# Splitting the first group's output and query products by tile, with five weight blocks kept in other buffers

## What was changed

Of the first group's eight output blocks the first two still serve both tiles. The other six are done for the first tile alone; the second tile's turns at them (steps `o1`) follow later, between the first tile's query steps and in slots 0 and 1. Query units q0 and q1 go by tile; q2 and q3 are put from slot 5 on instead of slot 1. Five weight blocks (the last four output blocks and the second query block) don't pass through the ring of three: they are loaded once, earlier, into `scores[:, 1]` and slots 0 to 7 of `v_ring`, and stay until both tiles have used them. The loads of the residual rows, the gain row and the keys are issued sooner.

```diff
+KEPT_BLOCKS = (U_O + 4, U_O + 5, U_O + 6, U_O + 7, U_Q + 1)
 def o_steps(g):
+    if g == 0:
+        return [("o", g, c, part) for c, part in o_order(g)[:2]]
     return [("o", g, c, part) for c, part in o_order(g)]
+def own_o(t, *parts):
+    return [("o1", t, c, part) for c, part in parts or o_order(0)[2:]]
 def front_steps(g):
...
-        out += turned[0] + o[2:4] + turned[1] + o[4:] + [("n2", 0, 1)]
+        out += turned[0] + own_o(0) + [("n2", 0, 1)]
...
-def first_queries():
-    turned, product = ([[(kind, t, half) for half in range(2)] for t in tiles_of(0)] for kind in ("n2_t", "p1"))
-    keyed = [[("q_t", t, 0), ("q_s", t, 0)] for t in tiles_of(0)]
-    return turned[0] + [("n2", 1, 1)] + product[0] + turned[1] + keyed[0] + product[1] + keyed[1]
+def query_of(t, u):
+    return [("p1", t, u, half) for half in range(2)], [("q_t", t, u), ("q_s", t, u)]
+def turned_norm(t):
+    return [("n2_t", t, half) for half in range(2)]
+def first_tile():
+    first, first_keys = query_of(0, 0)
+    second, second_keys = query_of(0, 1)
+    tops = [[("top", k, i) for i in range(6)] for k in range(2)]
+    out = [("y_t", "b", 1, half) for half in range(2)] + own_o(1, (1, 0)) + turned_norm(0)
+    out += first + [("un", 0)] + first_keys + tops[0] + [("g_exp", 0)] + tops[1] + [("g_norm", 0)]
+    out += own_o(1, (1, 1), (0, 2)) + second[:1] + own_o(1, (0, 3)) + second[1:]
+    return out + second_keys[:1] + own_o(1, (1, 2)) + second_keys[1:] + [("g_exp", 1)]
+def second_tile():
+    first, first_keys = query_of(1, 0)
+    second, second_keys = query_of(1, 1)
+    return [own_o(1, (1, 3)), [("n2", 1, 1)] + turned_norm(1) + first, first_keys[:1] + second[:1] + first_keys[1:],
+            second[1:], second_keys]
 def before_slots():
-    tops = [[("top", k, i) for i in range(6)] + [("g_exp", k)] for k in range(2)]
-    return (front_steps(0) + first_queries() + tops[0] + query_steps(0, [1])
-            + [("un", 0)] + tops[1] + [("g_norm", 0)])
+    return front_steps(0) + first_tile()
 def beside_slots():
...
     late = query_steps(0, [2, 3])
+    for n, steps in enumerate(second_tile()):
+        for step in steps:
+            put(n, step)
     for i, step in enumerate(late):
-        put(1 + 9 * i // len(late), step)
+        put(5 + 6 * i // len(late), step)
...
+        in_ring = [u for u in range(GROUPS * UNITS) if u not in KEPT_BLOCKS]
+        self.turn_of = {u: n for n, u in enumerate(in_ring)}
+        homes = [self.scores[:, 1]] + [self.v_ring[:, at:at + 2, :] for at in (6, 0, 2, 4)]
+        self.kept_block = {u: pieces(home) for u, home in zip(KEPT_BLOCKS, homes)}
...
+        elif step == ("y_n", 0):
+            before_out(0)
+            load_kept(U_O + 4)
+            load_kept(U_O + 5)
+        elif step == ("b_diag", 0, 1):
+            filled(step)
+            load_kept(U_O + 6)
+        elif step == ("b_diag", 1, 1):
+            filled(step)
+            load_kept(U_O + 7)
+        elif step == ("b_n", 1, 1):
+            sp.wait_ge(k.bn_full, 2)
+            load_kept(U_Q + 1)
...
+    def own_part(t, c, part):
+        w = block(0, U_O + o_order(0).index((c, part)))
+        if c == 0:
+            copied(("y_t", "b", t, part - 2))
+        ps, filled = again(("o", 0, c, t)) if part else open_(("o", 0, c, t))
+        for j in range(WCH):
+            last = mm(ps, k.yT[:, k.o_chunks[part] + j, cols(t)], w[:, j, :], start=(part == 0 and j == 0), stop=(part == 3 and j == WCH - 1))
+        if part == 3:
+            last.then_inc(filled, 1)
+        elif frees_block("o1", t, c, part):
+            last.then_inc(k.w_free, 1)
```

More of the change, by code:

```diff
@@ L414, in plan_banks @@
         if kind == "p1":
-            t, half = at
+            t, u, half = at
             if half == 0:
-                plan.take(("p", 0, "q0", t), pool, 1, 1, hold=True)
+                plan.take(("p", 0, f"q{u}", t), pool, 1, 1, hold=True)
             else:
-                plan.release(("p", 0, "q0", t))
+                plan.release(("p", 0, f"q{u}", t))
         elif kind == "p":
@@ L435, in plan_banks @@
                     plan.release(("z", t, u))
+        elif kind == "o1":
+            t, c, part = at
+            if part == 0:
+                plan.take(("o", 0, c, t), range(4), 1, 1, hold=True)
+            elif part == 3:
+                plan.release(("o", 0, c, t))
         elif kind == "o":
@@ L439, in plan_banks @@
                 if part == 0:
-                    plan.take(("o", g, c, lt), pool, 1, 1, hold=True)
+                    plan.take(("o", g, c, lt), pool if g else range(4), 1, 1, hold=True)
             for lt in range(GT):
@@ L467, in plan_banks, with frees_block @@
     return plan, at_acc, at_un
+def frees_block(kind, t, c, part):
+    return t == GT - 1 and (part == 0 if kind == "p1" else c == 1 and part < 2)
 def ordinals(program, *kinds):
@@ L487, in __init__ @@
         self.root_no = ordinals(program, "root")
-        self.half_no = {st: n for n, st in enumerate(st for st in program if (st[0] == "p" and st[3] == 0) or st == ("p1", GT - 1, 0) or (st[0] == "o" and st[3] < 3) or (st[0] == "zh" and st[3] == 0))}
+        self.half_no = {st: n for n, st in enumerate(st for st in program if (st[0] == "p" and st[3] == 0) or (st[0] in ("p1", "o1") and frees_block(*st)) or (st[0] == "o" and st[3] < 3) or (st[0] == "zh" and st[3] == 0))}
         self.ps = ctx.enter_context(nc.psum_tensor("ps", [P, 8, 512], F32))
@@ L636, in __init__ @@
         self.o_chunks = [0, 12, 4, 8]
+        in_ring = [u for u in range(GROUPS * UNITS) if u not in KEPT_BLOCKS]
+        self.turn_of = {u: n for n, u in enumerate(in_ring)}
+        self.in_ring = in_ring
+        pieces = lambda ap: ap.rearrange("p b n -> p (b n)").rearrange("p (c n) -> p c n", n=UNIT)
+        homes = [self.scores[:, 1]] + [self.v_ring[:, at:at + 2, :] for at in (6, 0, 2, 4)]
+        self.kept_block = {u: pieces(home) for u, home in zip(KEPT_BLOCKS, homes)}
         self.block_end = {}
@@ L642, in __init__ @@
                     + [("x", g, 2 * j + 1) for j in range(6)] + [("zh", g, u, half) if g else ("z", t, u) for u in range(2) for half in range(2)]
-                    + o_steps(g) + [("p", g, f"q{u}", half) if g or u else ("p1", GT - 1, half) for u in range(QUERY_UNITS) for half in range(2)])
+                    + o_steps(g) + (own_o(GT - 1) if g == 0 else [])
+                    + [("p", g, f"q{u}", half) if g or u > 1 else ("p1", GT - 1, u, half) for u in range(QUERY_UNITS) for half in range(2)])
             for i, step in enumerate(ends):
-                self.block_end.setdefault(step, []).append(g * UNITS + i)
+                if g * UNITS + i in self.turn_of:
+                    self.block_end.setdefault(step, []).append(self.turn_of[g * UNITS + i])
         sem = lambda name: ctx.enter_context(nc.semaphore(name))
@@ L652, in __init__ @@
         self.w_in = [sem(f"w{b}_in") for b in range(RW)]
+        self.kept_in = {u: sem(f"kept_block{u}_in") for u in KEPT_BLOCKS}
         self.x_here = [sem(f"x{b}_in") for b in range(2)]
@@ L715, in block @@
     def block(self, u):
+        if u in self.kept_block:
+            return self.kept_block[u]
         i = u % UNITS
-        return (self.wr_tall if i == U_AKV or U_X <= i < U_Z else self.wr)[:, u % RW]
+        return (self.wr_tall if i == U_AKV or U_X <= i < U_Z else self.wr)[:, self.turn_of[u] % RW]
     def block_src(self, u):
@@ L753, in copied, with load_block @@
         sp.wait_ge(k.copied[b.place], b.done)
-    def load_block(u):
-        if u >= RW:
-            end = next(step for step, blocks in k.block_end.items() if u - RW in blocks)
+    def load_block(turn):
+        u = k.in_ring[turn]
+        if turn >= RW:
+            end = next(step for step, turns in k.block_end.items() if turn - RW in turns)
             if end in k.half_no:
@@ L760, in load_block @@
             elif end[0] == "p1":
-                filled(("p", 0, "q0", GT - 1))
+                filled(("p", 0, f"q{end[2]}", GT - 1))
             elif end[0] == "zh":
@@ L767, in load_block, with load_kept @@
                 filled(end)
-        sp.dma_start(k.block(u), k.block_src(u)).then_inc(k.w_in[u % RW], 16)
+        sp.dma_start(k.block(u), k.block_src(u)).then_inc(k.w_in[turn % RW], 16)
+    def load_kept(u):
+        sp.dma_start(k.block(u), k.block_src(u)).then_inc(k.kept_in[u], 16)
     def load_x(t):
@@ L804, in before_out @@
     def before_out(g):
-        copied(("y_t", "b", g * GT + GT - 1, 1))
+        if g:
+            copied(("y_t", "b", g * GT + GT - 1, 1))
+        else:
+            filled(("c_s", 0, 1, 4 * GT - 1))
         for lt in range(GT):
@@ L888, in sync_program @@
             seg_rows(1)
-        elif kind == "y_t" and at[0] == "b" and at[1] % GT == GT - 1 and at[2]:
+        elif step == ("y_n", 0):
[11 more added lines that the diff above has]
+            load_kept(U_Q + 1)
+        elif kind == "y_t" and at[0] == "b" and at[1] >= GT and at[1] % GT == GT - 1 and at[2]:
```

(34 more changed lines are left out.)

## The program it belongs to

```python
# one layer, 1024 tokens of 1024 numbers, float32
u = rmsnorm(h, mix_norm)
proj = u @ w_in                                   # columns for three head groups A, B, C
y = concat([mixer_a(...), mixer_b(...), mixer_c(...)])   # 2048 wide
h = h + y @ w_out                                 # the output blocks
u = rmsnorm(h, ffn_norm)
q = (u @ w_query).reshape(b, s, 8, 2, 128)        # the query products
sc = einsum("bshtd,htkd->bshtk", q, sub_keys)     # 8 heads x 2 x 128 keys
# per head the best 16 of 16 x 16 pairs give 16 expert rows: 128 rows for each token
ue, ve = take(expert_u, idx), take(expert_v, idx)
h = h + (gelu(u . ue) * gates) @ ve
h = h + sigmoid(rmsnorm(h, ple_norm) @ w_gate) * (p @ w_proj)
```

## Where the time went without the edit

| | |
|---|---|
| median of 3 runs | 3502.51 us (3499.84 to 3517.86) |
| the profiled execution's own time | 3510.35 us |
| its span in the trace | 3508.6 us |
| mean granted TensorE clock | 0.813 |
| TensorE matmul, VectorE, GpSimd busy | 72%, 62%, 56% of the span |
| DMA | 1267.10 MB, mean 361 GB/s |

### One profiled run, no edit

How to read it: one execution, slowest core, us unless ns; L and a number is a source line. 1 busy time by engine, 2 the same in 40 slices (tenths; PEclk the granted TensorE clock), 3 DMA queues, 4 the chain that set the end, 5 groups by cost and what they waited for, 6 DMA issues and landing times.

```text
span 3508.6 us, 34112 instructions
## 1 busy us (share of the span) xinstructions
PE 2534.6 (72%) x11010; PEld 1233.3 (35%) x11010; DVE 2169.5 (62%) x5271; ACT 862.4 (25%) x2201; POOL 1968.1 (56%) x2064
## 2 busy tenths in 40 slices
PE   8999787877778677767768678767845545565556
PEld 5754355443334445322334445322311111111111
DVE  1346866676556776675666777675656656765640
ACT  3442332242233232230223223230211111111100
POOL 0003555566565665665565666665666666666663
PEclk9999897779999887878889876878967767767668
DMA  5437999899999998999999999999999999999996
GB/s 183 155 120 278 362 394 347 324 362 390 421 420 421 389 391 317 413 352 421 420 390 420 388 393 339 410 352 421 420 394 402 378 388 378 369 365 375 367 376 238
DMA packets 332296, 1267.10 MB, mean 361 GB/s; under 512 B 37288, under 2 KB 43600, under 8 KB 313432
## 3 DMA queue, kind: packets, MB, share of 16 engines
q0 software_dynamic: 294912, 1073.87, 78.3%
q1 hardware_dynamic: 37208, 191.04, 13.8%
HBM read 1256.22 MB, written 12.09 MB: 361 GB/s over the span
## 4 chain that ended last, share of the span: by engine, by line
PE 27%; POOL 17%; DVE 16%; issue 13%; another core or an unknown queue 12%; DMA 11%; ACT 4%; DVEq 0%; POOLq 0%; ACTq 0%
POOL v_ring L965 7%; POOL u_ring L951 7%; DVE u_ring L1775 7%; PE ps L1966 6%; DMA v_ring<-peer_v,idx_v 6%; PE ps L2263 5%; DMA u_ring<-peer_u,idx_u 4%; PE ps L2196 3%; PE ps L2100 2%; PE ps L2068 2%; PE ps L2092 1%; POOL front L965 1%; POOL front L951 1%; DVE front L1775 1%
## 5 line engine op out<-in xcount | busy, mean ns | idle before, releaser
L1775 DVE CUSTOM_DVE_ANT_0 u_ring<-u_ring,ps 128x1024 f32<-128x1024 f32 x917 | 1098.9, 1217 | 372.7 <-DMA u_ring<-peer_u,idx_u 272.8
L951 POOL DMA_INDIRECT u_ring<-peer_u,idx_u x917 | 880.2, 960 | 731.1 <-DVE idx_u L1747 292.4
L965 POOL DMA_INDIRECT v_ring<-peer_v,idx_v x920 | 881.9, 959 | 685.9 <-issue 230.9
L2263 PE MATMUL ps<-v_ring,spread 128*32 128x512 f32 x3680 | 726.7, 794 | 499.5 <-DMA v_ring<-peer_v,idx_v 264.2
L2263 PEld LDWEIGHTS ps<-v_ring,spread 128*32 128x32 f32 x3680 | 144.4, 131 | 867.2 <-issue 863.9
L1966 PE MATMUL ps<-front 128*128 128x512 f32 x992 | 442.3, 601 | 6.8 <-issue 6.0
L1966 PEld LDWEIGHTS ps<-front 128*128 128x128 f32 x992 | 186.8, 192 | 255.7 <-issue 255.4
L2196 PE MATMUL ps<-front 128*128 128x512 f32 x512 | 228.5, 601 | 4.1 <-issue 2.9
L2263 PE MATMUL ps<-front,spread 128*32 128x512 f32 x416 | 149.9, 892 | 110.9 <-DMA v_ring<-peer_v,idx_v 50.3
L2100 PE MATMUL ps<-front 128*128 128x256 f32 x768 | 201.4, 417 | 15.1 <-issue 8.9
L2100 PEld LDWEIGHTS ps<-front 128*128 128x128 f32 x768 | 156.8, 210 | 60.3 <-issue 36.8
(11 more groups left out here) (271 smaller groups left out, 3181.4 us busy)
## 6 DMA issues: line engine op xcount, KB each, us to landing
front<-weight_blocks SPq DMA_DIRECT2D x140, 1024.0 KB
v_ring<-peer_v,idx_v POOLq DMA_INDIRECT x920
u_ring<-peer_u,idx_u POOLq DMA_INDIRECT x917
front<-x SPq DMA_DIRECT2D x14, 512.0 KB
front<-c_bias_all SPq DMA_DIRECT2D x32, 192.0 KB
front<-keys_turned SPq DMA_DIRECT2D x4, 1024.0 KB
front<-ple_w_gate SPq DMA_DIRECT2D x1, 4096.0 KB
out<-front SPq DMA_DIRECT2D x7, 512.0 KB
```

The source lines that it names most:

```text
L951: nc.gpsimd.indirect_dma_start(row, None, io["peer_u"][0], bass.IndirectOffsetOnAxis(ap=k.idx_u[:, t % 2, j:j + 1], axis=0)).then_inc(here ...
L965: nc.gpsimd.indirect_dma_start(row, None, io["peer_v"][0], bass.IndirectOffsetOnAxis(ap=k.idx_v[:, m % 2, column:column + 1], axis=0)).the ...
L1775: nc.vector.tensor_tensor_reduce(out=row, in0=row, in1=k.un_ps, scale=1.0, scalar=0.0, op0=ALU.mult, op1=ALU.add, accum_out=k.dots[:, t % ...
L2263: last = mm(k.acc_ps[32 * j:32 * j + 32, half * 512:(half + 1) * 512], centres[:, at:at + 32], row[:, half * 512:(half + 1) * 512], start= ...
```

## On the chip

New time over old: 1.0036, so close to no change.

| | before | after |
|---|---|---|
| median of 21 runs each | 3512.51 us (3498.18 to 3534.67) | 3522.60 us (3512.82 to 3537.23) |
| ratio, 95% interval | | 1.0036 (1.0019 to 1.0053) |
| profiled execution's own time | 3510.35 us | 3518.51 us |
| its span | 3508.6 us | 3516.8 us |
| mean granted TensorE clock | 0.813 | 0.817 |

What follows compares the result with a forecast made beforehand. TensorE was taken to set the pace up to the first gather, the DMA engines after it. 17 to 18 us sooner, less 5.5 for transfers and 3 for normalisation, gave about 9 us net: 3493 us, range 3478 to 3509.

Steps and rivals of the forecast that it cites:

- the first tile's path is shorter: First tile's six output blocks: 20.6 us instead of 39.3, 1 us back for second-tile work ahead; first gather 17 to 18 sooner.
- So the end follows the start of the gathers: From the first gather on the DMA engines limit, so its head start reaches the end, less what transfers fall behind.
- the 9 us of net gain: Whole kernel: first gather 17 to 18 us sooner, less 5.5 for transfers and 3 for normalisation; about 9 us, 0.3%.
- the rival: TensorE finishes last queries some 7 us later, second group's front holds up value products: about 3509 us; no separate chance given.
- 3 us for it on VectorE: Second tile's normalisation, after slot 1 in VectorE's order, waits for TensorE's last output block: 3 us the seven-row ring doesn't cover.
- the 5.5 us for displaced transfers: Two x tiles and one weight block now load beside gathers: 2 MB at 366 GB/s, 5.5 us.
- The kept blocks cost nothing: Kept weight blocks load while the DMA queues are half idle, and should cost nothing.

## Afterwards

### Why the prediction was wrong

**The main cause.** The change brings the first gather 20.6 us forward, but TensorE ends the first group's last query unit, q3, 8.6 us later (356.4 against 347.8 us), and in this stretch the slots are tied to that end, not to the first gather. VectorE at slot 19 waits for ScalarE's exponential of head 2; ScalarE, in order, first copies the products and scores of q2 and q3. That one wait is 26.0 us where it was 3.3 us, and GpSimd stands still for 30.3 us. The gather behind it and those that follow up to number 44 are 7.8 to 7.9 us later than before, number 300 is 11.9 later, and the last one 6.9. Of the 7.9 us, 8.6 are TensorE's later end and 1.3 a table load that now stands ahead of the exponential; some 2 us less come from the copies before it, which in the one trace of the kernel before began that much late, for a reason it doesn't show. With the exponential and the next group's input norm moved ahead of those copies, on ScalarE alone and with TensorE as late as ever, the ratio to the kernel before fell from 1.0036 (1.0019 to 1.0053) to 0.999 (0.997 to 1.001). With 10.3 us of query products left out behind the second tile's norm, so that TensorE ended q3 at 347.7 us, it fell to 0.9989 (0.9967 to 1.001). The other way round, 10.3 us of extra products put ahead of q2 in the kernel before made its q3 end at 356.2 us and its gathers 28 and 44 leave 6.2 us later, with the first gather where it belongs; the time of that kernel, ratio 1.0016 (0.9995 to 1.0038), leaves open whether it was slower.

**Right: the first tile's path is shorter.** Forecast 17 to 18 us sooner for the first gather, measured 20.6. Its six output blocks took 20.84 us where 39.3 passed before, as reckoned (20.6), and the second tile's transposes and block put ahead of its own cost 0.3 us, not 1; about 2 us more came from everything ahead of them starting that much sooner in this trace, which is luck: of the six traces of this case three begin these blocks at 229.0 to 229.2 us and three at 230.9 to 231.2, two kernels built on the changed one among the late.

**Wrong: "So the end follows the start of the gathers".** This step failed, and with it the 9 us of net gain. It was read from a DMA share of 0.91 to 0.95 between 300 and 420 us. That share was no proof that the transfers were the limit there: the kernel before already waited 3.3 us at slot 19 for the same exponential (some 2 of them for that late start of ScalarE's copies) and, right behind it, 3.4 us for the next group's norm, and its GpSimd idled 7.67 us at that point. The slots had reached the end of q3 and caught it up. Starting 20 us sooner could only make that wait longer. In the changed kernel the share between 340 and 357 us fell to 0.44. With the wait taken away by ScalarE's new order, the gathers still didn't keep their head start: 21.6 us ahead of the kernel before at gather 28, they were 8.9 ahead at gather 44, behind 18.6 us of waiting for the first gelu. The question to ask of the trace was which step in the next 30 slots hangs on TensorE, on any engine, not how full the queues are.

**Half right: the rival.** It said that TensorE would finish the last queries some 7 us later (8.6 measured) and that this would eat the gain and cost 6.5 us over the kernel before (8 measured between the profiled executions, 10 between medians). Its place was wrong: it put the hold at the value products from slot 44 on, and it came at slot 19, through ScalarE's order. The mechanism was in sight, and yet the forecast was a gain, and the rival's 3509 us the upper end of the range.

**Missing: what the wait for the second tile's norm does to TensorE.** The prediction charged 3 us for it on VectorE, and VectorE did wait 3.25 us for the last output block. But TensorE had nothing to do in the meantime. From the start of the output blocks to q3's end it took 127.5 us, 10.7 more than before (it began 2.1 us sooner in the trace, so the end itself is 8.6 later): 5.1 of waiting for the norm, 3.5 of running slow after it (6.24 us for eight products that otherwise take 3.60, 1.97 for eight transposes that otherwise take 1.09), and about 1.9 of hand-offs to ScalarE between queries that now go tile by tile. The 5.1 us are the norm's own steps on VectorE and ScalarE, from the end of the tile's last output block at 292.6 us to the normalised tile at 297.6. With 10.3 us of the second tile's output products left out ahead of that norm, TensorE waited 10.4 us for it instead of 5.1, and from the start of the blocks to q3's end it saved 3.7 us: its last output block ended at 285.9 us, but VectorE, behind two heads' ranking, came to that tile's first sum at 289.5 only.

**Not tested: the 5.5 us for displaced transfers.** With the queues at 0.44 between 340 and 357 us they had room, so nothing in the trace charges for it; no run took it apart. The kept blocks cost nothing that shows: the products on them take 3.43 us a block and tile, without a wait.

**The level.** 3493 us stood on a median of three runs of the kernel before, 3502.5 us; over 21 runs it is 3512.5. Of the 13.6 us by which 3522.6 lies above the range's end of 3509, 10 are this level. The sign was wrong all the same: a gain of 9 us was forecast, and the medians are 10 us the other way.

What stays open: whether any of the 8.9 us that the kernel with ScalarE's changed order is ahead at gather 44 is kept to the end. In its trace the last gather is 0.5 us ahead; its median is 3.5 us below that of the kernel before, and the interval holds both none and all of it. The exponential and the norm were moved together, so their shares weren't separated. And the kernel with output products left out has a median 7 us below the changed kernel, which its 1.5 us at gather 28 don't explain; the intervals allow that it is noise.

### What to carry to other kernels

When a change starts a pipeline sooner by putting other work off, look for the first step of the pipeline that hangs on the deferred work, and follow it through each engine's own order: an unrelated copy ahead of a small exponential is enough to tie the whole pipeline to the slowest engine. If that step already waits in the kernel before, even a little, the head start is worth nothing there and the delay counts in full. A high DMA share next to such a wait isn't evidence of a transfer limit.

Work taken off an engine ahead of a wait for another engine's in-order step can come back as waiting: here 10.3 us less ahead of the wait moved the end by 3.7 us, and 10.3 us less behind it by 10.7.

### What the runs showed of the hardware

After 5.1 us without a matmul TensorE came back at the lower of its two levels: the granted clock was 1.00 in 250 to 292 us, and 0.57 in 298 to 307, with the eight products at 300.52 us taking 6.24 us instead of 3.60; 1.2 GHz is 0.50 of the 2.4, and the rest of the stretch was at the full clock again. In the kernel before, with no such wait, the same 9 us were at 1.00. The Trainium skill, "TensorE: Matmul & The Clock Gate", section "HAM oscillation — how this bites in real kernels", tells of the same thing with waits for DMA: TensorE is throttled in the wait, and the next burst starts cold. The trace agrees, with a wait for VectorE: 3.5 us of slow products and transposes on top of 5.1 us of waiting.

A table load of ScalarE lies on that path too, since the second tile's root follows an exponential: 1.28 us in the timeline, and the root starts right behind it. The root has changed the tables, so the exponential at slot 19 needs a load as well, 1.28 us at 357.07 us and a part of the 26.0 us; the kernel before had none there (its exponential follows the copies at once, at 350.47 us). The Trainium skill, "ScalarE: Activation LUTs", section "What ACT_TABLE_LOAD costs", gives about 1283 ns for the load and 1380 ns more for a drain, 2.66 us for a switch. The load agrees (1.28 us); no drain shows here, as the lines of the changed kernel's ScalarE lie within 0.02 us of each other ahead of the load and behind it, and the measurement decides:

```profile
294.30 0.19 ACT L1311 ACTIVATION_READ_ACCUMULATOR front<-tile_io 128x1 f32 x1
294.50 1.28 ACT L1065 ACT_TABLE_LOAD   x1
295.80 0.29 ACT L1065 ACTIVATE rs<-rs,eps 128x1 f32<-128x1 f32 x1
```
